# One-hot rows by compare-with-scalar, gated in the same instruction, and a bank that interleaves four tokens

## The chip, the core and the metric

The kernel runs on one core of one Trainium2 chip. A core has five engines that run side by side and wait for one another through semaphores: TensorE (PE in the profile), VectorE (DVE), ScalarE (ACT), GpSimd (POOL) and SyncE (SP), which here issues DMAs. The metric is the device time of one execution in microseconds (us); the median of several runs is given.

## The reference

The program is a two-layer encoder over 2 x 256 = 512 tokens of width 1024. Each layer has a mixer (retention and a gated delta rule), a cross attention and a feed-forward part with 16,384 experts, of which every token uses 128: 8 heads with 16 experts each. Only that last part matters here:

```python
s1, i1 = lax.top_k(sc[:, :, 0], PEER_TOPK)
s2, i2 = lax.top_k(sc[:, :, 1], PEER_TOPK)
cand_s = (s1[..., :, None] + s2[..., None, :]).reshape(t, PEER_HEADS, PEER_TOPK * PEER_TOPK)
cand_i = (i1[..., :, None] * PEER_NKEYS + i2[..., None, :]).reshape(t, PEER_HEADS, PEER_TOPK * PEER_TOPK)
top_s, top_pos = lax.top_k(cand_s, PEER_TOPK)
eidx = jnp.take_along_axis(cand_i, top_pos, axis=-1)
gate = jax.nn.softmax(top_s, axis=-1)
...
a = jax.nn.gelu(jnp.einsum('thkd,td->thk', u, xb).astype(jnp.float32))
wgt = (a * gb).astype(xb.dtype)
return jnp.einsum('thk,thkd->td', wgt, peer_v[eb])
```

The number of an expert is first key x 128 + second key. For three quarters of the tokens the kernel computes all experts densely and multiplies with a gate that is zero where the token didn't choose the expert. Such a token therefore needs a matrix of 128 first keys by 128 second keys in which its 128 chosen places hold their gates. All is fp32.

## The kernel before

Each layer runs as a row of stages with a barrier between them. The gate stage (`gate_stage`) lies between the selection of the experts (`select_stage`) and the expert products (`expert_stage`). It makes the dense gate matrices of 384 tokens and stores them in a DRAM tensor, `dense_gates`, from which the expert stage reads them back.

One token's matrix is one matmul over its 128 slots (the slots lie on the partitions): the stationary operand is the one-hot row of the second key times the gate, the moving operand is the one-hot row of the first key. `SL.idx` holds the two keys of every slot and token, `SL.g` the gates, `res.iota` the numbers 0 to 127.

The tokens go in groups of four (`SUB`), and a group fills one of four PSUM banks (`NR`). 96 groups make up the stage; 16 groups (64 tokens) are a block (`BLK`), and there are six blocks. A group passes through four engines:

- VectorE (L2097) writes the one-hot rows of both keys of the four tokens in one instruction, 1024 elements per partition, an equality of two broadcast operands. It waits until the matmuls of four groups earlier are done (`mm`), since `oh` has four slots.
- GpSimd (L2107, even groups) or ScalarE (L2145, odd groups, one instruction per token) multiplies the second key's rows with the gates into `gh`.
- TensorE (L2121) does the four matmuls into 128 neighbouring columns each; after every second group it adds one step of an "early" product (L2126, one expert tile that this stage computes ahead). An fp32 matmul is recorded as two instructions, so a group shows as 8.
- ScalarE (L2152) copies the bank into the block in SBUF. There the 64 tokens of a block lie side by side for each place of the matrix, so the bank, ordered by token, is turned while it is copied: neighbouring values of the bank go to places 64 values apart.

ScalarE's order is written out by hand: gating of group 1 and 3 of a batch between the copies of the batch before and of this one. At the end of a block it does one gelu (L2171) on the early product, and SyncE stores the block (`store`) and loads the next early tile. Two blocks are in SBUF in turn, `gate_block` and `last_gates`; the last block is stored by the expert stage. The first matmul of a layer also waits for the first early tile (`pu_in`). VectorE and GpSimd run a hardware loop with one batch of four groups in its body.

Of the kernel before, what the change touches and what calls it, by code (L numbers as in the profile page):

```python
# [18 lines left out]
ALU = mybir.AluOpType  # L19
ACT = mybir.ActivationFunctionType  # L20
# [5 lines left out]
P = 128  # L26
# [22 lines left out]
DTOK = DENSE * P  # L49
# [2009 lines left out]
def gate_stage(nc, res, SL, last_block, U, V):  # L2059

    PS = res.PS
    SUB = 4
    NR = 4
    BATCH = SUB * NR
    NBLK = DTOK // BLK
    with Stage(nc, "gate") as st:
        oh = st.sb("one_hots", [P, NR, 2, SUB, P])
        gh = st.sb("gated_one_hots", [P, NR, SUB, P])  # L2070
        gb = [st.sb("block", [P, P, BLK]), last_block]
        ok = st.sem("one_hots_ready")
        gp = st.sem("gated_by_pool")
        ga = st.sem("gated_by_scalar")
        mm = st.sem("four_tokens_done")
        cp = st.sem("bank_free")
        so = [st.sem(f"block{i}_stored") for i in range(2)]
        ahead = st.sem("first_expert_tiles_loaded")
        pu = st.sb("early_u", [P, 2, KC, P])
        pa = st.sb("early_a", [P, 2, DTOK])  # L2080
        pu_in = [st.sem(f"early_u{i}_loaded") for i in range(2)]
        pm = st.sem("early_product_done")
        pg = st.sem("early_gelu_done")
        ps = st.sem("early_a_stored")
        PER = BLK // BATCH
        b = st.block()

        def first(it, q):
            return it * BATCH + q * SUB

        @b.vector
        def _(dve):
            with dve.Fori(0, DTOK // BATCH) as it:
                for q in range(NR):
                    dve.wait_ge(mm, it * NR + q + 1)
                    shape = [P, 2, SUB, P]
                    dve.tensor_tensor(oh[:, q], SL.idx[:, :, bass.ds(first(it, q), SUB)][:, :, :, None].broadcast_to(shape),  # L2097
                                      res.iota[:, None, None, :].broadcast_to(shape), ALU.is_equal).then_inc(ok, 1)

        @b.gpsimd  # L2100
        def _(pool):

            with pool.Fori(0, DTOK // BATCH) as it:
                for q in range(0, NR, 2):
                    g = SL.g[:, bass.ds(first(it, q), SUB)][:, :, None].broadcast_to([P, SUB, P])
                    pool.wait_ge(ok, it * NR + q + 1)
                    pool.tensor_tensor(gh[:, q], oh[:, q, 1], g, ALU.mult).then_inc(gp, 1)  # L2107

        @b.tensor
        def _(pe):  # L2110
            pe.sem_inc(mm, NR)

            def batch(it, half, r):
                for q in range(NR):
                    if q % 2 == 0:
                        pe.wait_ge(gp, it * (NR // 2) + q // 2 + 1)
                    else:
                        pe.wait_ge(ga, it * (NR // 2) + q // 2 + 1)
                    pe.wait_ge(cp, it * NR + q + 1)
                    for k in range(SUB):  # L2120
                        i = pe.matmul(PS[:, q, k * P:(k + 1) * P], gh[:, q, k, :], oh[:, q, 0, k, :],  # L2121
                                      start=True, stop=True)
                    i.then_inc(mm, 1)
                    if q % 2 == 1:
                        k = (r * NR + q) // 2
                        i = pe.matmul(PS[:, 4 + half, 0:DTOK], pu[:, half, k, :], SL.xT[:, k, :],  # L2126
                                      start=k == 0, stop=k == KC - 1)
                        if k == KC - 1:
                            i.then_inc(pm, 1)

            with pe.Fori(0, NBLK // 2) as pair:
                for half in range(2):
                    pe.wait_ge(pu_in[half], 16 * pair + 16)
                    for r in range(PER):
                        batch((pair * 2 + half) * PER + r, half, r)

        @b.scalar
        def _(act):
            act.sem_inc(cp, NR)

            def gate(it, q):

                act.wait_ge(ok, it * NR + q + 1)
                for k in range(SUB):
                    i = act.activation(gh[:, q, k, :], oh[:, q, 1, k, :], ACT.Copy,  # L2145
                                       scale=SL.g[:, bass.ds(first(it, q) + k, 1)])
                i.then_inc(ga, 1)

            def take_out(half, it, r, parts):
                for q in parts:  # L2150
                    act.wait_ge(mm, it * NR + NR + q + 1)
                    act.copy(gb[half][:, :, bass.ds(r * BATCH + q * SUB, SUB)].rearrange("p i t -> p t i"),  # L2152
                             PS[:, q, :].rearrange("p (t i) -> p t i", t=SUB)).then_inc(cp, 1)

            with act.Fori(0, NBLK // 2) as pair:
                for half in range(2):

                    first_it = (pair * 2 + half) * PER
                    gate(first_it, 1)
                    gate(first_it, 3)  # L2160
                    act.wait_ge(so[half], 16 * pair + 16)
                    take_out(half, first_it, 0, (0, 1))
                    with act.Fori(1, PER) as r:
                        it = first_it + r
                        gate(it, 1)
                        take_out(half, it - 1, r - 1, (2, 3))
                        gate(it, 3)
                        take_out(half, it, r, (0, 1))
                    take_out(half, first_it + PER - 1, PER - 1, (2, 3))
                    act.wait_ge(pm, pair * 2 + half + 1)  # L2170
                    act.activation(pa[:, half], PS[:, 4 + half, 0:DTOK], ACT.Gelu_apprx_tanh).then_inc(pg, 1)  # L2171

        @b.sync
        def _(sp):
            for half in range(2):
                sp.sem_inc(so[half], 16)
                sp.dma_start(SL.ur[:, half], U[half]).then_inc(ahead, 16)
                sp.dma_start(SL.vr[:, half], V[half * P:(half + 1) * P, :]).then_inc(ahead, 16)

            def load(i, half):  # L2180
                sp.dma_start(pu[:, half], U[bass.ds(i * GROUP + EARLY_SEL * GROUP + GROUP - 1, 1)]
                             .rearrange("a p k e -> (a p) k e")).then_inc(pu_in[half], 16)

            load(0, 0)
            load(1, 1)

            def store_early(pair, half, more):
                sp.wait_ge(pg, pair * 2 + half + 1)
                sp.dma_start(res.early[bass.ds(pair * 2 + half + EARLY_SEL, 1)].rearrange("a p t -> (a p) t"),
                             pa[:, half]).then_inc(ps, 16)  # L2190
                if more:
                    load(pair * 2 + half + 2, half)

            def store(pair, half):
                sp.wait_ge(cp, NR + (pair * 2 + half + 1) * (BLK // SUB))
                sp.dma_start(res.gates[:, :, bass.ds((pair * 2 + half) * BLK, BLK)].rearrange("a b t -> b a t"),
                             gb[half][:]).then_inc(so[half], 16)

            with sp.Fori(0, NBLK // 2 - 1) as pair:
                for half in range(2):  # L2200
                    store(pair, half)
                    store_early(pair, half, True)
            store(NBLK // 2 - 1, 0)
            store_early(NBLK // 2 - 1, 0, False)
            store_early(NBLK // 2 - 1, 1, False)
            sp.wait_ge(ps, 16 * NBLK)
            sp.wait_ge(ahead, 64)
            sp.wait_ge(so[0], 16 * (NBLK // 2 + 1))
            sp.wait_ge(so[1], 16 * (NBLK // 2))
# [595 lines left out]
```

## Time and profile before

| | before |
|---|---|
| Median of 3 runs | 4379.02 us (4378.94 to 4389.61) |
| Span of the profiled execution, first to last instruction | 4377.0 us |
| Gate stage, first layer: first one-hots to end of the last gelu | 1020.88 to 1183.03 us |
| TensorE busy in the whole span | 3997.6 us (91%) |
| VectorE | 3043.9 us (70%) |
| ScalarE | 1512.5 us (35%) |
| GpSimd | 1384.3 us (32%) |

The profile is one execution. Of it the span is known; what lies around the span is the difference to the measured times. Rows that group instructions give a count, the sum of their busy time and the mean length of one in ns, and then the engine's idle time ahead of them. Rows of the timeline begin with the start in us from the start of the span and the length in us; "x7" means that seven instructions in a row are taken together, from the start of the first to the end of the last, and a bracket holds the idle time ahead and who ended it. Lengths of neighbouring instructions on one engine can overlap, so from a merged row one gets the step from start to start: (length of the row less the length of one) / (count - 1). In windows each engine has its busy time in us and its instructions in brackets, in the order PE, PEld (weight loads), DVE, ACT, POOL, and then the granted TensorE clock (1.00 is 2.4 GHz, half of it 1.2 GHz), the busy share of the DMA engines and GB/s.

### The profile page before, as it was taken

The page shows a single profiled execution, that of the slowest core. Times are in us where ns is not written, and L with a number is a line of the kernel's source. Part 1 is how long each engine was busy: PE and PEld are TensorE (multiplying, and loading weights), DVE is VectorE, ACT ScalarE, POOL GpSimd, SP SyncE. Part 2 cuts the span into 40 slices and gives each one's busy share as a digit, 9 for nine tenths or more (in the row PEclk, how much of TensorE's full clock was granted, in tenths as well). Part 3 has the DMA queues.
Part 4 walks back from the last instruction along what each step waited for, and adds up shares of the span by engine and source line. Part 5 has one row for each costly group of instructions (what it writes and reads, how often), then busy time and mean ns, then how long its engine had stood idle before and what let it go on. Part 6 is the DMA issues. An engine that isn't in the chain of part 4 may idle for free. (4 is left out here: it accounts for less than half of the span.)

```text
span 4377.0 us, 60302 instructions
## 1 busy us (share of the span) xinstructions
PE 3997.6 (91%) x20042; PEld 3424.6 (78%) x20042; DVE 3043.9 (70%) x5075; ACT 1512.5 (35%) x2288; POOL 1384.3 (32%) x952
## 2 busy tenths in 40 slices
PE   8958898997889999999998689989978999999998
PEld 6757787776678888889876587877766788888897
DVE  3378432598878888888733674335977788888887
ACT  2142322116833333333321523222168233333333
POOL 0044212064433333333201332121544333333332
PEclk9979999999999999999999799999999999999999
DMA  3200322223798888888632003222247988888886
GB/s 117 69 10 1 116 77 73 81 86 100 196 322 296 295 300 297 293 302 279 211 107 59 10 1 125 68 82 79 80 123 212 309 300 297 293 300 298 292 283 207
DMA packets 473558, 770.99 MB, mean 176 GB/s; under 512 B 242896, under 2 KB 293840, under 8 KB 473168
## 3 DMA queue, kind: packets, MB, share of 16 engines
q1 hardware_dynamic: 399696, 500.85, 35.1%
q0 software_dynamic: 73728, 268.47, 18.1%
q8 instruction: 70, 1.15, 0.1%
q14 instruction: 64, 0.52, 0.0%
HBM read 706.57 MB, written 62.65 MB: 176 GB/s over the span
## 5 line engine op out<-in xcount | busy, mean ns | idle before, releaser
L2398 POOL DMA_INDIRECT exp_u_gathered<-in_peer_u,row_experts x256 | 400.0, 1562 | 1174.1 <-DVE exp_row_a L2503 1083.3
L125 PE MATMUL banks<-exp_v_hi,exp_w_hi 128*128 128x512 f32 x1536 | 609.0, 397 | 42.9 <-DVE exp_w_lo L2537 42.9
L126 PE MATMUL banks<-exp_v_hi,exp_w_lo 128*128 128x512 f32 x1536 | 603.1, 393 | 0.0
L127 PE MATMUL banks<-exp_v_lo,exp_w_hi 128*128 128x512 f32 x1536 | 600.4, 391 | 0.0
L125 PE MATMUL banks<-act_hi,exp_uT_hi 128*128 128x384 f32 x1632 | 555.1, 340 | 13.2 <-DVE exp_uT_lo L2498 13.2
L127 PE MATMUL banks<-act_lo,exp_uT_hi 128*128 128x384 f32 x1632 | 554.3, 340 | 0.0
L126 PE MATMUL banks<-act_hi,exp_uT_lo 128*128 128x384 f32 x1632 | 554.1, 340 | 0.0
L2498 DVE TENSOR_TENSOR exp_uT_lo<-uT_raw,exp_uT_hi 128x1024 fp32r<-128x1024 f32 x208 | 254.7, 1225 | 250.6 <-ACT exp_uT_hi L2453 250.6
L2460 ACT CAST exp_v_hi<-v_raw 128x1024 fp32r<-128x1024 f32 x256 | 267.4, 1044 | 427.0 <-PE banks L127 412.3
L125 PEld LDWEIGHTS banks<-exp_v_hi,exp_w_hi 128*128 128x128 f32 x1536 | 289.9, 189 | 126.0 <-DVE exp_w_lo L2537 63.6
L127 PEld LDWEIGHTS banks<-exp_v_lo,exp_w_hi 128*128 128x128 f32 x1536 | 290.4, 189 | 62.7
L2511 DVE SCALAR_TENSOR_TENSOR residual<-v_gathered,exp_row_w,residual 128x1024 f32<-128x1024 f32 x256 | 328.3, 1282 | 15.6
L126 PEld LDWEIGHTS banks<-exp_v_hi,exp_w_lo 128*128 128x128 f32 x1536 | 290.2, 189 | 56.3
L2453 ACT CAST exp_uT_hi<-uT_raw 128x1024 fp32r<-128x1024 f32 x208 | 218.2, 1050 | 331.9 <-PE banks L127 319.8
L2524 DVE TENSOR_TENSOR exp_v_lo<-v_raw,exp_v_hi 128x1024 fp32r<-128x1024 f32 x256 | 312.0, 1219 | 14.9 <-ACT exp_v_hi L2460 14.3
L125 PEld LDWEIGHTS banks<-act_hi,exp_uT_hi 128*128 128x128 f32 x1632 | 307.7, 189 | 16.9 <-DVE exp_uT_lo L2498 14.5
L126 PEld LDWEIGHTS banks<-act_hi,exp_uT_lo 128*128 128x128 f32 x1632 | 307.7, 189 | 2.4
L2398 POOL DMA_INDIRECT v_gathered<-in_peer_v,row_experts x256 | 283.4, 1107 | 82.7 <-issue 77.4
L2097 DVE TENSOR_TENSOR gate_one_hots<-slot_keys,iota 128x1024 f32<-128x1024 f32 x192 | 294.4, 1601 | 20.9 <-PE banks L2121 18.0
L127 PEld LDWEIGHTS banks<-act_lo,exp_uT_hi 128*128 128x128 f32 x1632 | 307.6, 188 | 0.0
L2503 DVE CUSTOM_DVE_ANT_0 exp_u_gathered<-exp_u_gathered,rows 128x1024 f32<-128x1024 f32 x256 | 298.0, 1220 | 0.0
L2121 PEld LDWEIGHTS banks<-gate_one_hots,gate_gated_one_hots 128*128 128x128 f32 x1536 | 187.5, 196 | 114.0 <-issue 44.7
(373 smaller groups left out, 8017.5 us busy)
## 6 DMA issues: line engine op xcount, KB each, us to landing
v_raw<-in_peer_v SPq DMA_DIRECT2D x256, 512.0 KB, 5.4
uT_raw<-in_peer_uT SPq DMA_DIRECT2D x208, 512.0 KB, 5.0
exp_gates<-dense_gates SPq DMA_DIRECT2D x256, 192.0 KB, 5.0
win_project_raw<-in_w_in SPq DMA_DIRECT2D x32, 1024.0 KB, 5.5
dense_gates<-gate_block SPq DMA_DIRECT2D x6, 4096.0 KB, 20.8
sel_early_u<-in_peer_uT SPq DMA_DIRECT2D x40, 512.0 KB, 3.5
cross_raw<-in_w_xkv SPq DMA_DIRECT2D x16, 1024.0 KB, 5.0
wpq_project_raw<-in_peer_wq SPq DMA_DIRECT2D x16, 1024.0 KB, 5.1
```

Source lines behind the costliest of these rows:

```text
L125: pe.matmul(out, lhs[0], rhs[0], start=first, stop=False)
L126: pe.matmul(out, lhs[1], rhs[0], start=False, stop=False)
L127: return pe.matmul(out, lhs[0], rhs[1], start=False, stop=last)
L2097: dve.tensor_tensor(oh[:, q], SL.idx[:, :, bass.ds(first(it, q), SUB)][:, :, :, None].broadcast_to(shape), res.iota[:, None, None, :].broa ...
L2121: i = pe.matmul(PS[:, q, k * P:(k + 1) * P], gh[:, q, k, :], oh[:, q, 0, k, :], start=True, stop=True)
L2398: pool.indirect_dma_start(out, None, table, bass.IndirectOffsetOnAxis(SL.row_idx[:, slot:slot + 1], 0)).then_inc(done, 16)
L2453: act.copy(uh[:, slot], ur[:, slot]).then_inc(uho, 1)
L2460: act.copy(vh[:, e], vr[:, e % 2]).then_inc(vho, 1)
L2498: dve.tensor_tensor(ul[:, slot], ur[:, slot], uh[:, slot].bitcast(F32), ALU.subtract).then_inc(ulo, 1)
L2503: dve.tensor_tensor_reduce(out=gu[:, e], in0=gu[:, e], in1=SL.rows[:], scale=1.0, scalar=0.0, op0=ALU.mult, op1=ALU.add, accum_out=ra[:, e ...
L2511: dve.scalar_tensor_tensor(out=X[:, DENSE, :], in0=gv[:, e], scalar=rw[:, e:e + 1], in1=X[:, DENSE, :], op0=ALU.mult, op1=ALU.add).then_in ...
L2524: dve.tensor_tensor(vl[:, e], vr[:, e % 2], vh[:, e].bitcast(F32), ALU.subtract).then_inc(vlo, 1)
```

## The change

VectorE makes both one-hot rows of each token with a compare-with-scalar: `res.iota` against one key per partition. For the second key the same instruction multiplies with the gate, a second scalar per partition. So a group takes eight instructions of 128 elements, and the gating on GpSimd and ScalarE, the buffer `gh` and its semaphores go. The loop on VectorE is written out (no hardware loop), since each instruction names its token's column. TensorE waits for VectorE directly, and writes token `k` of a group into columns k, k+4, k+8, ... of the bank. ScalarE copies a bank in its order, so that runs of four values go to four neighbouring places of the block; its copies now run in one loop over a block's batches.

```diff
-            with dve.Fori(0, DTOK // BATCH) as it:
-                for q in range(NR):
-                    dve.wait_ge(mm, it * NR + q + 1)
-                    shape = [P, 2, SUB, P]
-                    dve.tensor_tensor(oh[:, q], SL.idx[:, :, bass.ds(first(it, q), SUB)][:, :, :, None].broadcast_to(shape),
-                                      res.iota[:, None, None, :].broadcast_to(shape), ALU.is_equal).then_inc(ok, 1)
-
-        @b.gpsimd
-        def _(pool):
-
-            with pool.Fori(0, DTOK // BATCH) as it:
-                for q in range(0, NR, 2):
-                    g = SL.g[:, bass.ds(first(it, q), SUB)][:, :, None].broadcast_to([P, SUB, P])
-                    pool.wait_ge(ok, it * NR + q + 1)
-                    pool.tensor_tensor(gh[:, q], oh[:, q, 1], g, ALU.mult).then_inc(gp, 1)
+            for n in range(DTOK // SUB):
+                q = n % NR
+                dve.wait_ge(mm, n + 1)
+                for k in range(SUB):
+                    t = n * SUB + k
+                    dve.tensor_scalar(oh[:, q, 0, k, :], res.iota[:], SL.idx[:, 0, t:t + 1], None, ALU.is_equal)
+                    i = dve.tensor_scalar(oh[:, q, 1, k, :], res.iota[:], SL.idx[:, 1, t:t + 1], SL.g[:, t:t + 1],
+                                          ALU.is_equal, ALU.mult)
+                i.then_inc(ok, 1)
...
-                    if q % 2 == 0:
-                        pe.wait_ge(gp, it * (NR // 2) + q // 2 + 1)
-                    else:
-                        pe.wait_ge(ga, it * (NR // 2) + q // 2 + 1)
+                    pe.wait_ge(ok, it * NR + q + 1)
                     pe.wait_ge(cp, it * NR + q + 1)
+                    four = PS[:, q, :].rearrange("p (i t) -> p i t", t=SUB)
                     for k in range(SUB):
-                        i = pe.matmul(PS[:, q, k * P:(k + 1) * P], gh[:, q, k, :], oh[:, q, 0, k, :],
+                        i = pe.matmul(four[:, :, k], oh[:, q, 1, k, :], oh[:, q, 0, k, :],
                                       start=True, stop=True)
...
-            def gate(it, q):
-
-                act.wait_ge(ok, it * NR + q + 1)
-                for k in range(SUB):
-                    i = act.activation(gh[:, q, k, :], oh[:, q, 1, k, :], ACT.Copy,
-                                       scale=SL.g[:, bass.ds(first(it, q) + k, 1)])
-                i.then_inc(ga, 1)
-
-            def take_out(half, it, r, parts):
-                for q in parts:
+            def take_out(half, it, r):
+                for q in range(NR):
                     act.wait_ge(mm, it * NR + NR + q + 1)
-                    act.copy(gb[half][:, :, bass.ds(r * BATCH + q * SUB, SUB)].rearrange("p i t -> p t i"),
-                             PS[:, q, :].rearrange("p (t i) -> p t i", t=SUB)).then_inc(cp, 1)
+                    act.copy(gb[half][:, :, bass.ds(r * BATCH + q * SUB, SUB)],
+                             PS[:, q, :].rearrange("p (i t) -> p i t", t=SUB)).then_inc(cp, 1)
...
-                    gate(first_it, 1)
-                    gate(first_it, 3)
                     act.wait_ge(so[half], 16 * pair + 16)
-                    take_out(half, first_it, 0, (0, 1))
-                    with act.Fori(1, PER) as r:
-                        it = first_it + r
-                        gate(it, 1)
-                        take_out(half, it - 1, r - 1, (2, 3))
-                        gate(it, 3)
-                        take_out(half, it, r, (0, 1))
-                    take_out(half, first_it + PER - 1, PER - 1, (2, 3))
+                    with act.Fori(0, PER) as r:
+                        take_out(half, first_it + r, r)
```

On VectorE, at the start of the gate stage, this stands before and now (`gate_one_hots` is `oh`, `slot_keys` is `SL.idx`, `slot_gates` is `SL.g`; ISA and REGISTER_ALU rows are the loop's register work):

```order
-L2093 UNCONDITIONAL_BRANCH
-L2093 ISA
-L2097 ISA
-L2097 TENSOR_TENSOR gate_one_hots<-slot_keys,iota 128x1024
-L2095 REGISTER_ALU
...
+L2095 TENSOR_SCALAR gate_one_hots<-iota,slot_keys 128x128
+L2096 TENSOR_SCALAR gate_one_hots<-iota,slot_keys,slot_gates 128x128
```

The pair of new rows stands 384 times in a layer, four times for each group, where one row stood per group in a loop.

On ScalarE, in the first block's loop of the stage (`gate_gated_one_hots` is `gh`, `gate_block` the block in SBUF):

```order
-L2145 ISA
-L2145 ACTIVATE gate_gated_one_hots<-gate_one_hots,slot_gates 128x128
...
-L2152 COPY gate_block<-banks 128x4x128
...
+L2133 ISA
+L2133 COPY gate_block<-banks 128x128x4
+L2132 REGISTER_ALU
```

The gating between the copies is gone, and the innermost run of a copy is the four tokens, no longer the 128 keys.

## Rows read from the trace of the kernel before

**Rows 1.** Windows, first layer's gate stage: busy us (instructions), clock, DMA share.
```profile
1070.00:1095.00 25.00, 21.37 (x148) 16.99 (x147) 24.85 (x17) 25.00 (x51) 14.95 (x9) 1.00 0.75 197
1095.00:1120.00 25.00, 21.37 (x147) 16.99 (x146) 24.88 (x17) 24.99 (x51) 14.95 (x9) 1.00 0.75 198
```

**Rows 2.** The page's costliest groups: shapes, count, busy us, mean ns, idle.
```profile
L2097 DVE TENSOR_TENSOR gate_one_hots<-slot_keys,iota 128x1024 f32<-128x1024 f32 x192 | 294.4, 1601 | 20.9 <-PE banks L2121 18.0
```

**Rows 3.** Timeline of one cycle: start us, length us, engine, line, count.
```profile
1091.67 1.86 POOL L2107 TENSOR_TENSOR gate_gated_one_hots<-gate_one_hots,slot_gates 128x512 f32<-128x512 f32 x1 [1.25 <-DVE gate_one_hots L2097]
...
1092.78 1.28 ACT L2145 ACTIVATE gate_gated_one_hots<-gate_one_hots,slot_gates 128x128 f32<-128x128 f32 x4
...
1093.66 2.05 PE L2121 MATMUL banks<-gate_one_hots,gate_gated_one_hots 128*128 128x128 f32 x16 [0.42 <-POOL gate_gated_one_hots L2107]
...
1096.78 2.05 PE L2121 MATMUL banks<-gate_one_hots,gate_gated_one_hots 128*128 128x128 f32 x16 [0.42 <-POOL gate_gated_one_hots L2107]
```

**Rows 4.** Line 2097, whole program: ns min/median/max, first and last start.
```profile
L2097 DVE TENSOR_TENSOR gate_one_hots<-slot_keys,iota x192: 1209/1226/2062, 1020.9 to 3353.8; 128x1024 f32<-128x1024 f32 x192
```

**Rows 5.** Timeline of VectorE in the gate stage, first layer.
```profile
1033.82 1.23 DVE L2097 TENSOR_TENSOR gate_one_hots<-slot_keys,iota 128x1024 f32<-128x1024 f32 x1 [7.47 <-PE banks L2121]
1035.53 50.87 DVE L2097 TENSOR_TENSOR gate_one_hots<-slot_keys,iota 128x1024 f32<-128x1024 f32 x33 [0.48 <-PE banks L2121]
...
1162.96 14.82 DVE L2097 TENSOR_TENSOR gate_one_hots<-slot_keys,iota 128x1024 f32<-128x1024 f32 x10 [0.63 <-PE banks L2121]
```

**Rows 6.** Timeline of VectorE in the gate stage, second layer.
```profile
3210.63 1.23 DVE L2097 TENSOR_TENSOR gate_one_hots<-slot_keys,iota 128x1024 f32<-128x1024 f32 x1 [6.87 <-PE banks L2121]
...
3265.43 89.57 DVE L2097 TENSOR_TENSOR gate_one_hots<-slot_keys,iota 128x1024 f32<-128x1024 f32 x58 [0.62 <-PE banks L2121]
```

**Rows 7.** Timeline of ScalarE at the end of the first layer's gate stage.
```profile
1182.52 0.51 ACT L2171 ACTIVATE gate_early_a<-banks 128x384 f32<-128x384 f32 x1
```

**Rows 8.** Timeline, VectorE, selection stage: 128-element operations with constants.
```profile
990.39 0.22 DVE L1938 TENSOR_SCALAR sel_past_row_start<-sel_best_positions_f 128x128 f32<-128x128 f32 x1
...
990.93 0.22 DVE L1938 TENSOR_SCALAR sel_past_row_start<-sel_best_positions_f 128x128 f32<-128x128 f32 x1
```

**Rows 9.** Timeline, VectorE, line 1577: one scalar per partition from memory.
```profile
601.87 0.61 DVE L1577 TENSOR_SCALAR mixer_out<-mixer_out,cross_inverse 128x256 f32<-128x256 f32 x2
```

**Rows 10.** Timeline of VectorE, line 251: the same kind, four times as long.
```profile
16.14 2.08 DVE L251 TENSOR_SCALAR win_norm_xn<-residual,win_norm_rs 128x1024 f32<-128x1024 f32 x3 [1.13 <-POOL win_norm_rs L228]
```

**Rows 11.** Groups by shape, VectorE: lines 1577 and 251, for the length of one.
```profile
L1577 DVE TENSOR_SCALAR mixer_out<-mixer_out,cross_inverse 128x256 f32<-128x256 f32 x32 | 9.9, 350 | 0.6
...
L251 DVE TENSOR_SCALAR win_norm_xn<-residual,win_norm_rs 128x1024 f32<-128x1024 f32 x6 | 4.2, 749 | 2.3 <-POOL win_norm_rs L228 2.3
```

**Rows 12.** Timeline of TensorE where nothing holds it, first layer's gate stage.
```profile
1036.12 1.95 PE L2121 MATMUL banks<-gate_one_hots,gate_gated_one_hots 128*128 128x128 f32 x16
1037.90 0.81 PE L2126 MATMUL banks<-v_gathered,gate_early_u 128*128 128x384 f32 x2
1038.55 1.95 PE L2121 MATMUL banks<-gate_one_hots,gate_gated_one_hots 128*128 128x128 f32 x16
```

**Rows 13.** Groups by shape, ScalarE: 512 elements, copied, scaled, unscaled.
```profile
L2152 ACT COPY gate_block<-banks 128x512 f32 x72 | 70.1, 1075 | 0.0
...
L1119 ACT COPY mixer_out<-banks 128x512 f32<-128x512 f32 x48 | 28.1, 586 | 95.6 <-PE banks L1077 95.6
...
L570 ACT ACTIVATE retc_y<-delta_rows,retc_taps 128x512 f32<-128x512 f32 x24 | 17.3, 721 | 0.6 <-DMA retc_taps<-in_gdn_conv 0.6
L575 ACT ACTIVATE delta_rows<-retc_y 128x512 f32<-128x512 f32 x24 | 15.1, 630 | 8.6 <-DVE retc_y L512 8.1
```

**Rows 14.** DMA issues: the stores of whole gate blocks, KB each, us to landing.
```profile
dense_gates<-gate_block SPq DMA_DIRECT2D x6, 4096.0 KB, 20.8
```

**Rows 15.** Windows of 25 us in the delta stage and in the selection stage.
```profile
290.00:315.00 25.00, 18.07 (x135) 17.13 (x134) 10.38 (x21) 9.45 (x17) 12.75 (x10) 0.90 0.00 1
...
840.00:865.00 25.00, 25.00 (x108) 16.64 (x106) 24.63 (x177) 6.38 (x11) 0.00 (x0) 1.00 0.28 95
```

More of the change, by code:

```diff
@@ L2069, in gate_stage @@
         oh = st.sb("one_hots", [P, NR, 2, SUB, P])
-        gh = st.sb("gated_one_hots", [P, NR, SUB, P])
         gb = [st.sb("block", [P, P, BLK]), last_block]
         ok = st.sem("one_hots_ready")
-        gp = st.sem("gated_by_pool")
-        ga = st.sem("gated_by_scalar")
         mm = st.sem("four_tokens_done")
```

## The prediction

> **What bounds the kernel now.** The change touches one stage, the gates, which runs twice (once per layer), so I read that stage alone. First the windows: in 25 us of its steady part ScalarE is busy for 25.00 us, VectorE for 24.85 and TensorE for 21.37, at a granted clock of 1.00 [rows 1]. Three engines are close to full, and freeing one of them is worth nothing unless the other two get faster as well. Then the timeline: TensorE starts a new cycle of two groups (eight tokens) at 1093.66 and 1096.78, so 3.12 us per cycle, 1.56 us per group of four tokens, and what ends its wait is GpSimd's gating [rows 3]. Over the long run VectorE is what counts the time: its 5th group starts at 1033.82 and its 96th ends at 1162.96 + 14.82 = 1177.78, so 92 groups take 143.96 us, **1.565 us each** [rows 5]. In the second layer it is 3210.63 to 3265.43 + 89.57 = 3355.00, **1.569 us each** [rows 6]. The first four groups go ahead while the stage waits for a load; they cost nothing now, and won't after the change either.
>
> Why is VectorE at 1.57? Its one instruction per group takes 1226 ns in the median, 1209 at best, yet 2062 at worst and 1601 in the mean [rows 2, 4]. It is long whenever GpSimd's gating of 1.86 us [rows 3] runs beside it. That is an inference from the spread; the timeline doesn't name the resource.
>
> TensorE by itself would be faster. Where nothing holds it, it begins a cycle at 1036.12 and the next at 1038.55 [rows 12]: 2.43 us for two groups, **1.215 us per group**. So 1.215 is the floor that the stage can reach by relieving VectorE and ScalarE.
>
> **The change, part by part.** *GpSimd and ScalarE lose the gating.* GpSimd has nothing left in this stage, so VectorE no longer competes with it. ScalarE keeps one copy per group, now out of a bank where the four values of one place lie side by side and into runs of four. That copy lies between 586 ns (512 elements, dense on both sides) and today's 1075 ns (every value to a place of its own) [rows 13]. Even the upper end is under every cadence considered below, so it is hidden, and only the last copy of a layer counts, in the tail.
>
> *VectorE gets eight instructions per group in place of one.* This is the term that decides. The old instruction compares 1024 elements at about one per cycle (1226 ns for 1024). The new ones are compare-with-scalar, and rows of this kind run at twice that pace: 749 ns for 1024 elements and 350 for 256 [rows 11] is 399 ns for 768 elements, 0.52 ns each. So 1024 elements would need only 532 ns in all; but there are eight fixed parts to pay. What counts is not the length of one but the step from start to start, since they overlap:
> - with constants, 128 elements: four steps from 990.39 to 990.93 [rows 8], 135 ns each, of which 128 x 0.52 = 67 ns are elements and 68 are fixed;
> - with one scalar per partition read from memory, 256 elements: two take 0.61 us and one 0.350 [rows 9, 11], a step of 260 ns; 1024 elements: three take 2.08 and one 0.749 [rows 10, 11], a step of (2.08 - 0.749)/2 = 666 ns. Taking off the elements (133 and 533) leaves 127 and 133 ns fixed. So a scalar from memory adds about 63 ns to the step, whatever the length. At 128 elements I take 131 + 67 = **198 ns**.
>
> Four of the eight have one such scalar (the key); the other four have two (key and gate). No row shows two. The bounds: the second scalar comes free, 198 ns, or it costs as much again, 198 + 63 = 261 ns. I see no reason why it should cost less than nothing. I take 261: the first one adds a full fixed 63 ns at both lengths, which looks like a read that the stream has to wait for, and a second read in line is the nearer case. ScalarE's scaling from memory behaves likewise, 721 against 630 ns, +91 [rows 13], but there too with one scalar.
>
> The Trainium skill (page "ScalarE: Activation LUTs", section "What ACT_TABLE_LOAD costs") says that on ScalarE each per-partition operand adds about 93 ns, each, which the +91 of this trace bears out for one; about VectorE it says nothing. By that rule carried over, the second scalar is not free and the sum is the one I take.
>
> So a group costs VectorE 4 x 198 + 4 x 261 = **1.836 us**, against 1.565 now, and 4 x 198 x 2 = 1.584 if the second scalar is free. VectorE is then the only engine above 1.215, and it has no other work. TensorE waits for it, and behind the waiting matmuls only the early product stands, one per two groups.
>
> *TensorE writes every fourth column.* Its count of matmuls is the same, 16 recorded instructions per two groups, 1.95 us, the last one 275 ns of it long, so about 0.112 us apart (1.95 - 0.275 = 1.675 over 15) [rows 12]. No row of this kernel shows a matmul that writes with a step. Lower bound: no dearer, 0.112. Upper bound: twice, 0.224. It becomes the bound only above (1.836 - 0.32)/8 = 0.19 us, since 0.32 us of a group (half of 2.43 less 16 x 0.112) go to the early product. I take it as hidden.
>
> *VectorE's loop is written out, 768 instructions.* Fetching them might stall. The selection stage is written out too and runs 177 instructions in 25 us with VectorE busy for 24.63 of them [rows 15]; here 25 us hold 25/1.836 x 8 = 109. I cost it at nothing; the bound is a few waits of about a us per layer.
>
> *The stores.* A block of 16 groups is stored in 20.8 us [rows 14]; 16 x 1.836 = 29.4 us hide that more easily than today's 25.
>
> *The tail of a layer.* From the end of VectorE's last one-hots to the end of the last gelu it takes 1182.52 + 0.51 - 1177.78 = 5.25 us now [rows 5, 7], through gating, matmuls, copy and gelu. Without gating it is 7 x 0.112 + 0.275 = 1.06 us of matmuls, a copy of 0.6 to 1.07 and 0.51 of gelu: 2.2 to 2.6. I take a gain of 2.8 us per layer.
>
> **The sum.** First layer 92 x (1.836 - 1.565) = 24.9, second 92 x (1.836 - 1.569) = 24.6, less 2 x 2.8: +43.9 us. The profiled execution has a span of 4377.0 us; the median of the runs is 4379.0, 2.0 us more, and the 43.9 go on top of it: **4423 us**, 1.0% slower.
>
> **The rivals.**
> - *Second scalar free (4376.5 us, no change).* 92 x (1.584 - 1.565) + 92 x (1.584 - 1.569) = 3.1, less 5.6 of tails: -2.5 us. For it speaks that both scalars could be fetched in one go; nothing in the trace decides.
> - *Scalars cost nothing in small operations, faster (4329 us).* At 135 ns a step VectorE would need 1.08 us per group, less than TensorE's 1.215. Then the next late thing is the store, 20.8 us per 16 groups, 1.30 each: 92 x (1.30 - 1.567) = -24.6 per layer, about -50 in all, since that end is set by the store and not by the tail. Against it stand rows 9 to 11, at two lengths. The Trainium skill ("VectorE: DVE Perf Modes", section "The TRN2 errata — SBUF-src ops pay a fixed extra latency per instruction") gives 58 cycles plus the elements over the pace, whatever the operands; its section also advises large tiles. By its formula, an estimate, the step is 127 ns and this rival wins; rows 8 agree with it at 135, rows 9 and 10 do not.
> - *Matmuls slowed by their stepped writes (4473 us, slower still).* At 0.224 us apart a group takes 8 x 0.224 + 0.32 = 2.11 us: 92 x (2.11 - 1.567) x 2 = 100, less 5.6, +94. It decides from 0.19 us on, 1.7 times today's. Against it: 128 columns in 0.112 us at 2.4 GHz are about two cycles a column, so there may be slack in the writing. The Trainium skill ("PSUM — Partial Sum Buffer", section "Specifications (TRN2)") says that any non-contiguous pattern there slows matmuls significantly; no row here shows it, and it names no factor.
> - *TensorE's clock falls (4532 us).* With VectorE at 1.836 TensorE idles more, and its busy share goes from 21.37 of 25 us towards 18. One window with 18.07 us busy was granted 0.90 [rows 15]. If the clock stayed at 1.2 GHz, a group would take 2.43 us, 92 x 0.86 x 2 = 159 less 5.6, +153. A lasting fall is unlikely: at that clock TensorE has no idle time left, and four buffered groups swallow a short one.
> - *It doesn't do what it says.* ScalarE's copy may stay at 1075 ns; that changes nothing, as shown.
>
> **How the numbers follow.** Forecast (4423) 0.55; second scalar free (4376.5) 0.23; scalars free (4329) 0.06; stepped writes (up to 4473) 0.11; clock 0.05. The range takes in the first two with the errors of their steps (5 ns a step is 8 x 0.005 x 184 = 7 us) and the lower part of the stepped writes: **4370 to 4445 us**; 0.2 stay outside. The forecast's own range is 4416 to 4431. This kernel can be measured to about 0.3% (13 us). Faster by more: 0.06 and a little of the second case, 0.08. Same: 0.20. Slower: 0.72.
>
> **What would show it.** In the new profile VectorE's groups must show about 283 ns (rows 11 less 128 or 896 elements) for one scalar and about 345 for two; two equal lengths mean the second is free. VectorE should be nearly full in the stage, GpSimd empty, ScalarE under 60%, and TensorE's waits ended by VectorE. If TensorE is full instead, see whether its instructions are 0.112 us apart. The stage should grow by about 22 us per layer and nothing else should move. Wrong would be: an average step of 200 ns or less, or stepped writes at over 0.19 us.

## The result, and the profile of the changed kernel

| | before | changed |
|---|---|---|
| median of the runs timed side by side, us | 4384.32 | 4438.06 |
| ratio (95% interval) | 1 | 1.0102 (1.0075 to 1.013) |
| forecast | | 4423, range 4370 to 4445 |
| span of the profiled execution, us | 4377.0 | 4436.5 |
| gate stage, first one-hots to last gelu, us (layer 1 / 2) | 162.2 / 162.0 | 180.2 / 181.2 |

The changed kernel is 1.0% slower, which is the forecast's sign and size. The two gate stages are 37.3 us longer together (1039.29 to 1219.48 us and 3241.27 to 3422.50 in the changed kernel). The spans differ by more, 59.5 us. In all nine profiled executions the delta stage, whose code the change leaves alone, takes either 157 to 159 us or 172 to 174 us, layer by layer (from the first to the last instruction on its tiles, `dlta`). The profiled execution of the changed kernel has one long one, the one of before none. So gate stages are compared with gate stages below. The medians carry a scatter of some 15 us: that of the kernel before came out between 4379 and 4395 us from one set of runs to another.

First the windows of the changed kernel in the steady part (columns as in [rows 1]: length, then PE, PEld, DVE, ACT and POOL busy us with instructions, clock, DMA share, GB/s):

```profile
1095.00:1120.00 25.00, 20.42 (x126) 14.78 (x125) 25.00 (x112) 8.66 (x15) 0.00 (x0) 1.00 0.61 162
1120.00:1145.00 25.00, 20.41 (x126) 14.77 (x125) 25.00 (x112) 8.66 (x15) 0.00 (x0) 1.00 0.61 163
```

Set beside [rows 1]: VectorE is full, 112 instructions in 25 us, which is 14 groups. ScalarE has fallen from 25 us to 8.66 and GpSimd from 14.95 to nothing. TensorE is at 20.4, at an unchanged clock of 1.00. The DMA share went down with the pace, from 0.75 to 0.61. Two engines were relieved, and the one that now does their gating sets the time.

The groups by line over the whole program (busy us and mean ns of one, then idle time ahead):

```profile
L2096 DVE TENSOR_SCALAR gate_one_hots<-iota,slot_keys,slot_gates 128x128 f32<-128x128 f32 x768 | 267.6, 348 | 0.0
L2095 DVE TENSOR_SCALAR gate_one_hots<-iota,slot_keys 128x128 f32<-128x128 f32 x768 | 221.3, 288 | 10.1 <-PE banks L2110 8.8 <-PEq L2102 1.4
L2133 ACT COPY gate_block<-banks 128x512 f32 x96 | 56.2, 585 | 163.8 <-PE banks L2110 163.8
```

Line 2095 is the compare with one scalar (the key), line 2096 the one with two (key and gate). Their mean lengths differ by 60 ns. VectorE waits 10.1 us in both layers together, all at the stage's start. The copy of a bank is at 585 ns, where [rows 13] had 1075.

The timeline of VectorE in the first layer, at the 5th group, in the middle and at the end (start us, length us):

```profile
1050.51 0.28 DVE L2095 TENSOR_SCALAR gate_one_hots<-iota,slot_keys 128x128 f32<-128x128 f32 x1 [3.89 <-PE banks L2110]
...
1100.02 0.35 DVE L2096 TENSOR_SCALAR gate_one_hots<-iota,slot_keys,slot_gates 128x128 f32<-128x128 f32 x1
1100.27 0.29 DVE L2095 TENSOR_SCALAR gate_one_hots<-iota,slot_keys 128x128 f32<-128x128 f32 x1
1100.47 0.35 DVE L2096 TENSOR_SCALAR gate_one_hots<-iota,slot_keys,slot_gates 128x128 f32<-128x128 f32 x1
...
1216.74 0.35 DVE L2096 TENSOR_SCALAR gate_one_hots<-iota,slot_keys,slot_gates 128x128 f32<-128x128 f32 x1
```

The steps are what counts: a pair takes 0.45 us (1100.02 to 1100.47), of which the two-scalar one takes 0.25 (to 1100.27) and the one-scalar one 0.20. From the 5th group to the end it is 1216.74 + 0.35 - 1050.51 = 166.58 us for 92 groups, **1.811 us per group** where [rows 5] gave 1.565. In the second layer (3252.94 to 3420.12) it is 1.817, against 1.569 [rows 6].

What TensorE waits for in the first layer's stage, up to 1210 us (us in total, times, longest):

```profile
PEld banks L2110 <- DVE gate_one_hots L2096: 61.2, 84, 0.8
...
PE banks L2110 <- DVE gate_one_hots L2096: 27.3, 42, 0.7
```

Both its weight loads and its matmuls wait for line 2096, VectorE's last instruction of a group, where [rows 3] had GpSimd's gating.

### The profile page after: what moved, and what is told of

It is laid out like the page before. It is cut to its first block and busy times, and to the rows that moved or that the text cites. A ratio compares the mean times of both kernels' runs of the same rounds, so it can differ in the third digit from the quotient of the medians.

```text
span 4436.5 us, 60078 instructions
## 1 busy us (share of the span) xinstructions
PE 4031.1 (91%) x20042; PEld 3434.5 (77%) x20042; DVE 3112.2 (70%) x6419; ACT 1331.3 (30%) x1904; POOL 1203.3 (27%) x856
## 5 line engine op out<-in xcount | busy, mean ns | idle before, releaser
L125 PE MATMUL banks<-act_hi,exp_uT_hi 128*128 128x384 f32 x1632 | 554.6, 340 | 11.2 <-DVE exp_uT_lo L2471 11.2
L2110 PEld LDWEIGHTS banks<-gate_one_hots 128*128 128x128 f32 x1536 | 189.4, 194 | 151.7 <-DVE gate_one_hots L2096 127.5
L2110 PE MATMUL banks<-gate_one_hots 128*128 128x128 f32 x1536 | 223.1, 290 | 78.6 <-DVE gate_one_hots L2096 56.6
```

The lines of the kernel that those rows point to most:

```text
L125: pe.matmul(out, lhs[0], rhs[0], start=first, stop=False)
L2110: i = pe.matmul(four[:, :, k], oh[:, q, 1, k, :], oh[:, q, 0, k, :], start=True, stop=True)
```

## Experiments

**One scalar per instruction.** The changed kernel with the gate taken out of the second-key instruction:

```diff
-                    i = dve.tensor_scalar(oh[:, q, 1, k, :], res.iota[:], SL.idx[:, 1, t:t + 1], SL.g[:, t:t + 1],
-                                          ALU.is_equal, ALU.mult)
+                    i = dve.tensor_scalar(oh[:, q, 1, k, :], res.iota[:], SL.idx[:, 1, t:t + 1], None, ALU.is_equal)
```

> The changed kernel with the gate left out of the second key's instruction, so that all eight instructions of a group read one scalar from memory and the dense gates are ones and zeros. Theory (the stage is paced by VectorE, and each scalar read from memory adds about 62 ns to an instruction's step): lengths fall from 348 to about 288 ns, the group from 1.81 to 8 x 0.196 = 1.57 us, each gate stage by 92 x 0.24 = 22 us, the whole by 44 us, to within 5 us of the kernel before. Rival (TensorE's stepped writes pace the stage): the time stays that of the changed kernel, within 5 us.

Measured: 4395.07 us, ratio 0.9995 (0.9967 to 1.0023) to the kernel before; 1.579 and 1.582 us per group; stages of 159.8 and 159.7 us. Its groups in the first layer, up to 1180 us, and one window:

```profile
L2095 DVE TENSOR_SCALAR gate_one_hots<-iota,slot_keys 128x128 f32<-128x128 f32 x345 | 93.7, 272 | 7.3 <-PE banks L2109 6.5 <-PEq L2101 0.7
L2096 DVE TENSOR_SCALAR gate_one_hots<-iota,slot_keys 128x128 f32<-128x128 f32 x345 | 93.6, 271 | 0.0
```

```profile
1095.00:1120.00 25.00, 21.81 (x144) 17.27 (x144) 25.00 (x129) 9.81 (x17) 0.00 (x0) 1.00 0.75 196
```

VectorE is still full, now with 129 instructions instead of 112 in 25 us: eight equal steps of 0.197 us. The whole loss of the change sits in the gate's part of that one instruction. Eight instructions with one scalar each cost 1.58 us, nearly what the one wide compare cost beside GpSimd's gating, 1.57.

**The second operation with a constant.** The run above takes out the multiplication and the second scalar at once, so it can't say which of them costs. Here the multiplication stays, by a constant:

```diff
-                    i = dve.tensor_scalar(oh[:, q, 1, k, :], res.iota[:], SL.idx[:, 1, t:t + 1], SL.g[:, t:t + 1],
+                    i = dve.tensor_scalar(oh[:, q, 1, k, :], res.iota[:], SL.idx[:, 1, t:t + 1], 1.0,
                                           ALU.is_equal, ALU.mult)
```

> The changed kernel with the gate in the second operation of the second-key instruction replaced by the constant 1.0: the instruction still compares and then multiplies, but reads one scalar from memory and not two (the gates are left out of the computation). The run with one-scalar instructions throughout took away the multiplication and the second scalar together, so it can't tell which of them costs the 60 ns. Theory: it is the read of the scalar. Then this instruction has the length of the one-scalar compare (271 to 288 ns), the cadence is about 1.58 us per group and the time within 6 us of the kernel before. Rival: it is the second arithmetic step. Then the length stays at 330 to 348 ns, the cadence at 1.81 us per group and the time 37 to 54 us above the kernel before.

Measured: 4390.81 us, ratio 1.001 (0.9985 to 1.0035); 1.568 and 1.572 us per group. Its two lines over the whole program (ns: min/median/max):

```profile
L2095 DVE TENSOR_SCALAR gate_one_hots<-iota,slot_keys x768: 276/294/320, 1039.0 to 3370.9; 128x128 f32<-128x128 f32 x192
```

```profile
L2096 DVE TENSOR_SCALAR gate_one_hots<-iota,slot_keys x768: 277/294/321, 1039.2 to 3371.1; 128x128 f32<-128x128 f32 x192
```

Compare alone and compare with multiplication are equally long, 294 ns, and the step is the same. The multiplication adds nothing here; it is the second value per partition, taken from memory, that costs.

**Without the interleaving.** The changed kernel with matmuls that write 128 neighbouring columns, as before, and the copy that turns them:

```diff
-                    four = PS[:, q, :].rearrange("p (i t) -> p i t", t=SUB)
                     for k in range(SUB):
-                        i = pe.matmul(four[:, :, k], oh[:, q, 1, k, :], oh[:, q, 0, k, :],
+                        i = pe.matmul(PS[:, q, k * P:(k + 1) * P], oh[:, q, 1, k, :], oh[:, q, 0, k, :],
...
-                    act.copy(gb[half][:, :, bass.ds(r * BATCH + q * SUB, SUB)],
-                             PS[:, q, :].rearrange("p (i t) -> p i t", t=SUB)).then_inc(cp, 1)
+                    act.copy(gb[half][:, :, bass.ds(r * BATCH + q * SUB, SUB)].rearrange("p i t -> p t i"),
+                             PS[:, q, :].rearrange("p (t i) -> p t i", t=SUB)).then_inc(cp, 1)
```

> The changed kernel with the bank ordered by token again: TensorE writes 128 neighbouring columns, ScalarE turns the bank while it copies, as in the kernel before. Theory (VectorE paces): VectorE's step stays 1.81 us per group, ScalarE's copy goes back from 585 to about 1070 ns and stays hidden, the tail of a layer grows by 0.5 us: within 5 us of the changed kernel, about 45 us over the kernel before. Rival (stepped writes slow TensorE, and that costs the time): faster than the changed kernel by more than 20 us.

Measured: 4439.01 us, ratio 1.0085 (1.0058 to 1.0113); 1.816 and 1.817 us per group. ScalarE's copy, first layer, and the steady window:

```profile
L2132 ACT COPY gate_block<-banks 128x512 f32 x48 | 49.7, 1046 | 61.7 <-PE banks L2109 61.7
```

```profile
1095.00:1120.00 25.00, 20.41 (x126) 14.78 (x125) 25.00 (x112) 14.86 (x15) 0.00 (x0) 1.00 0.62 163
```

The copy costs 1046 ns instead of 585, ScalarE is busy for 14.86 us instead of 8.66, and VectorE has the same 112 instructions in the same 25 us. In this kernel the interleaved bank buys 0.29 us once per layer, in the tail: from VectorE's end to the end of the last gelu it is 2.68 us here and 2.39 in the changed kernel.

**The interleaving alone**, put into the kernel before (the gating stays on GpSimd and ScalarE):

```diff
-                        i = pe.matmul(PS[:, q, k * P:(k + 1) * P], gh[:, q, k, :], oh[:, q, 0, k, :],
+                        i = pe.matmul(PS[:, q, :].rearrange("p (i t) -> p i t", t=SUB)[:, :, k], gh[:, q, k, :], oh[:, q, 0, k, :],
...
-                    act.copy(gb[half][:, :, bass.ds(r * BATCH + q * SUB, SUB)].rearrange("p i t -> p t i"),
-                             PS[:, q, :].rearrange("p (t i) -> p t i", t=SUB)).then_inc(cp, 1)
+                    act.copy(gb[half][:, :, bass.ds(r * BATCH + q * SUB, SUB)],
+                             PS[:, q, :].rearrange("p (i t) -> p i t", t=SUB)).then_inc(cp, 1)
```

> The kernel before with the interleaved bank alone; one-hots by broadcast and gating by GpSimd and ScalarE as before. Theory (before the change VectorE, lengthened by GpSimd beside it, paces the stage at 1.56 us per group): ScalarE falls from 25.00 of 25 us busy to about 19, the group stays at 1.56 us, the whole within 8 us of the kernel before. Rival (ScalarE paced the stage before): the group falls towards 1.3 us, where the stores of 20.8 us per 16 groups take over, about 45 to 50 us faster than the kernel before.

Measured: 4393.13 us, ratio 0.9991 (0.9963 to 1.0019); 1.560 us per group in both layers. Window, and VectorE's group in the first layer up to 1180 us:

```profile
1095.00:1120.00 25.00, 21.64 (x146) 16.85 (x147) 25.00 (x17) 18.52 (x50) 14.86 (x8) 1.00 0.75 195
```

```profile
L2097 DVE TENSOR_TENSOR gate_one_hots<-slot_keys,iota 128x1024 f32<-128x1024 f32 x88 | 135.4, 1610 | 8.8 <-PE banks L2121 7.9 <-DVE row_experts L2053 0.8
```

ScalarE, which [rows 1] showed busy for 25.00 of 25 us, has 6.5 us to spare here and the pace is as it was. It was full because it had just enough to do, not because it set the time. VectorE's compares keep their mean of 1.6 us.

**GpSimd left out.** The kernel before with the interleaved bank and no gating by GpSimd:

```diff
-        @b.gpsimd
-        def _(pool):
...
-                    pool.tensor_tensor(gh[:, q], oh[:, q, 1], g, ALU.mult).then_inc(gp, 1)
...
-                        pe.wait_ge(gp, it * (NR // 2) + q // 2 + 1)
+                        pe.wait_ge(ok, it * NR + q + 1)
```

> The kernel before with the interleaved bank, and with GpSimd's gating of the even groups left out (those groups' tokens are stored ungated; ScalarE still gates the odd groups). Theory: VectorE paced the kernel before at 1.56 us per group only because GpSimd's tensor operations lengthened its 1,024-element comparisons from 1.21 us to up to 2.06 us. With GpSimd idle their mean should fall from 1,601 ns to about 1,215 ns in every row, VectorE should no longer be busy for all of each stretch, and the stage should be paced by what comes next, the stores at about 1.30 us per group (20.8 us for 16 groups): about 112 groups x 0.26 = 25 to 30 us less in each layer, a ratio of about 0.988 against the kernel before. Rival: the comparisons are long for another reason (TensorE's reads of the one-hot tiles, the stores), and their mean stays at about 1,600 ns, the cadence at 1.56 us and the time within 5 us of the kernel before.

Measured: 4367.72 us, ratio 0.9945 (0.9916 to 0.9973); stages of 145.7 and 145.3 us; 1.402 and 1.405 us per group. VectorE's line over the whole program, then its timeline around one stall, then TensorE's wait there:

```profile
L2096 DVE TENSOR_TENSOR gate_one_hots<-slot_keys,iota x192: 1215/1224/1227, 1037.0 to 3337.6; 128x1024 f32<-128x1024 f32 x192
```

```profile
1074.05 16.95 DVE L2096 TENSOR_TENSOR gate_one_hots<-slot_keys,iota 128x1024 f32<-128x1024 f32 x14 [0.31 <-PE banks L2111]
1095.60 1.23 DVE L2096 TENSOR_TENSOR gate_one_hots<-slot_keys,iota 128x1024 f32<-128x1024 f32 x1 [4.60 <-PE banks L2111]
1097.25 1.23 DVE L2096 TENSOR_TENSOR gate_one_hots<-slot_keys,iota 128x1024 f32<-128x1024 f32 x1 [0.42 <-PE banks L2111]
1098.78 18.25 DVE L2096 TENSOR_TENSOR gate_one_hots<-slot_keys,iota 128x1024 f32<-128x1024 f32 x15 [0.31 <-PE banks L2111]
```

```profile
1093.45 2.00 PE L2111 MATMUL banks<-gate_one_hots 128*128 128x128 f32 x8 [3.42 <-DMA gate_early_u<-in_peer_uT]
```

The compares take 1.22 us in every single case, where [rows 4] ran from 1209 to 2062 ns and the run with the interleaving alone had a mean of 1610. So GpSimd's work beside them was what stretched them, and VectorE with GpSimd, not ScalarE, paced the kernel before. The expected gain came only in part: 16.5 us per layer and not 25 to 30. Between stalls a group now takes 18.25/15 = 1.217 us. But once per two blocks TensorE waits for a tile of the early product, and VectorE loses 4.6 us behind it. The load of that tile ends the wait, and the load itself is issued late, behind a store. SyncE's queue on the same stretch:

```profile
1069.53 0.42 SPq L2186 DMA_DIRECT2D dense_gates<-gate_block  x1
1070.15 18.65 SPq L2179 DMA_DIRECT2D early_activations<-gate_early_a  x1
1089.09 0.35 SPq L2171 DMA_DIRECT2D gate_early_u<-in_peer_uT  x1
```

The issue of the small store (line 2179) takes 18.65 us behind the store of the block, where it takes 0.33 at its shortest. The load follows at 1089.09, as the block's store is about to land (1090.55), and lands at 1093.19; TensorE starts at 1093.45. So a store and a load in line set this wait. What an earlier load would give no run shows.

**Gating split between ScalarE and VectorE.** Odd groups: the wide compare, gated by ScalarE. Even groups: a wide compare for the first key and four two-scalar instructions for the second. GpSimd idle, bank interleaved:

```diff
+                if q % 2:
...
+                else:
+                    shape = [P, SUB, P]
+                    dve.tensor_tensor(oh[:, q, 0], SL.idx[:, 0, t:t + SUB][:, :, None].broadcast_to(shape),
+                                      res.iota[:, None, :].broadcast_to(shape), ALU.is_equal)
+                    for k in range(SUB):
+                        i = dve.tensor_scalar(oh[:, q, 1, k, :], res.iota[:], SL.idx[:, 1, t + k:t + k + 1],
+                                              SL.g[:, t + k:t + k + 1], ALU.is_equal, ALU.mult)
```

> Interleaved bank, GpSimd idle, work split by what each part was seen to cost: in odd groups VectorE makes both keys' rows with one broadcast comparison of 1024 elements (step 1.14 us without GpSimd beside it) and ScalarE gates the four tokens; in even groups VectorE makes the first key's rows with one broadcast comparison of 512 elements (about 0.60) and the gated second key's rows with four two-scalar instructions of 0.257. Theory: (1.14 + 0.60 + 1.03)/2 = 1.385 us per group, over the 1.215 of TensorE and the 1.30 of the stores, so 92 x (1.567 - 1.385) = 17 us less per layer than the kernel before: 4345 where that has 4379, 0.8% faster. Rival (the broadcast comparison stays long without GpSimd, at a mean of 1.6 us): 1.61 us per group, no faster than the kernel before.

Measured: **4361.01 us, ratio 0.9914 (0.9886 to 0.9943)** to the kernel before; stages of 146.0 and 148.3 us; faster than both. Its window and VectorE's timeline:

```profile
1095.00:1120.00 25.00, 23.63 (x167) 20.11 (x166) 24.85 (x54) 20.09 (x55) 0.00 (x0) 1.00 0.83 216
```

```profile
1099.48 1.22 DVE L2097 TENSOR_TENSOR gate_one_hots<-slot_keys,iota 128x1024 f32<-128x1024 f32 x1
1100.62 0.69 DVE L2101 TENSOR_TENSOR gate_one_hots<-slot_keys,iota 128x512 f32<-128x512 f32 x1
1101.22 1.11 DVE L2104 TENSOR_SCALAR gate_one_hots<-iota,slot_keys,slot_gates 128x128 f32<-128x128 f32 x4
1102.25 1.22 DVE L2097 TENSOR_TENSOR gate_one_hots<-slot_keys,iota 128x1024 f32<-128x1024 f32 x1
```

Two groups take 1102.25 - 1099.48 = 2.77 us, 1.385 each in the steady part (1.413 and 1.433 over all 92, with stalls at the starts of blocks). The four two-scalar instructions take 1.03 us here (1101.22 to 1102.25), 0.257 each, the same as in the changed kernel. Paid for half of the groups only, and with GpSimd's stretching gone, they are a gain: 2.77 us for two groups, against 3.12 [rows 3].

**The changed kernel once more**, unaltered, against the kernel before.

> The changed kernel once more, unaltered, in more executions. Its gate stages are together 37 us longer than those of the kernel before in the profiled executions; the difference of the medians was 54 us over four executions each. Theory: nothing but the gate stage differs, and the rest is the delta stage's scatter, which falls on either kernel; the difference over more executions then comes out at 37 to 46 us (a ratio of 1.0085 to 1.0105). Rival: something outside the gate stage costs another 15 us or so in the changed kernel; then it stays above 50 us.

Measured: 4432.58 against 4387.05 us, +45.5, ratio 1.0098 (1.0069 to 1.0126). The interval, about +30 to +55 us, would still leave room for the rival; the stages don't. In its profiled execution both delta stages take 159.3 us, 2.0 more each than in the one shown of before. The span is 4416.0 us, 39.0 above the 4377.0 of before, and the gate stages are 181.4 us each, 38.7 more in sum. With the delta stages' 4.0 that is 42.7, so all other stages together are 3.7 us shorter: nothing outside the gate stage costs 15 us.

## Why the prediction was right, point by point

- *VectorE as the bound, and the path* (right). VectorE full, GpSimd empty, ScalarE at 35%, TensorE's waits ended by VectorE: all four marks are in the windows and waits of the changed kernel.
- *The step of the one-scalar compare* (right). Forecast 198 ns; measured 1.579/8 = 197 in the run with one scalar throughout.
- *The second scalar* (the choice was right, its size 4 ns too high). The forecast took 261 ns out of 198 to 261. Measured: a group of 1.811 is 0.453 per pair, less 0.197 leaves 0.256. So the second scalar adds 59 ns to the step, much as the first adds 62 (197 against the 135 of [rows 8]). The forecast's reason, a second read in line, has its support in the run with a constant: same arithmetic, no read, no cost. How the engine makes these reads no run shows.
- *The cadence* (slightly over-sized). 1.836 was forecast, 1.811 and 1.817 measured: 92 x (0.025 + 0.019) = 4.0 us less than the sum had.
- *The tail* (right). From the end of VectorE's work (1216.74 + 0.35) to the end of the last gelu, in the timeline of ScalarE,

```profile
1218.43 0.58 ACT L2133 COPY last_gates<-banks 128x512 f32 x1 [1.22 <-PE banks L2110]
1218.99 0.49 ACT L2144 ACTIVATE gate_early_a<-banks 128x384 f32<-128x384 f32 x1
```

  it is 1219.48 - 1217.09 = 2.4 us, against 5.25: a gain of 2.86, forecast 2.8.
- *The sum.* 92 x (0.246 + 0.248) less 2 x 2.86 is 39.7 us, and the stages grew by 37.3 (38.7 in the second execution). The remaining 2.4 us are at the stage's start, where the 5th group comes 11.2 and 11.7 us after the first in the changed kernel and 12.9 and 12.3 in the one before. In the second execution, with its own 1.813 us per group, the remainder is 0.8. The forecast's +43.9 is 5 to 7 us too much for the stage. That the differences of the medians lie above it (+45.5 and +53.7) does not make it too small: they carry the delta stage's scatter, and the 4438 measured lies above the forecast's own range of 4416 to 4431. How close the total came owes something to that scatter; the stage is the better test.
- *Stepped writes* (right to take as hidden). TensorE where nothing holds it, first layer of the changed kernel:

```profile
1052.38 1.95 PE L2110 MATMUL banks<-gate_one_hots 128*128 128x128 f32 x16
1054.17 0.81 PE L2115 MATMUL banks<-v_gathered,gate_early_u 128*128 128x384 f32 x2
1054.82 1.95 PE L2110 MATMUL banks<-gate_one_hots 128*128 128x128 f32 x16
```

  Sixteen matmuls in 1.95 us and a cycle of 1054.82 - 1052.38 = 2.44: within 0.01 us what [rows 12] show for neighbouring columns. The rival at 0.224 us apart is excluded. The Trainium skill's rule ("PSUM — Partial Sum Buffer", section "Specifications (TRN2)") that a non-contiguous pattern slows matmuls significantly is not borne out by these 128-column float32 writes at every fourth place.
- *Small operations at their plain pace, 4329 us* (excluded). The Trainium skill's 58 cycles plus the elements over the pace ("VectorE: DVE Perf Modes", section "The TRN2 errata — SBUF-src ops pay a fixed extra latency per instruction") gave an estimate of 127 ns a step. Measured are 197 with one scalar from memory and 256 with two; the form with constants [rows 8] is the only one near it. The time named for this rival is probably too low as well: in the run without GpSimd VectorE needs 1.217 us per group between stalls, and the stage came to 1.402 per group, not to the 1.30 of the stores alone.
- *The clock* (right). 1.00 in the steady windows shown, with TensorE busy for 20.4 of 25 us.
- *Costs taken at nothing* (right). The written-out loop leaves no idle time in VectorE: 25.00 of 25 us. The copy is hidden at 585 ns and, in the kernel without the interleaving, at 1046.

## What to carry to other kernels

When three engines are nearly full, ask which of them stretches and which merely keeps up; here relieving ScalarE changed nothing and silencing GpSimd changed a good deal. Price a small instruction by the step from start to start, and count its scalars from memory: at 128 elements each one added about 60 ns to 135, so eight small instructions with twelve scalars lost to one wide compare, gated by other engines, although they run at twice its pace per element. Work moved off a neighbour costs on the engine that takes it: moving GpSimd's half of the gating to VectorE gained 0.9%, moving all of it lost 1.0%.

## What the hardware showed that was not expected

**Length is not cost.** In the second execution of the changed kernel the same instructions are longer in the record and no slower. Whole program, ns min/median/max:

```profile
L2096 DVE TENSOR_SCALAR gate_one_hots<-iota,slot_keys,slot_gates x768: 338/388/448, 1022.8 to 3399.4; 128x128 f32<-128x128 f32 x192
```

VectorE's timeline, early and in the middle of the first layer:

```profile
1034.84 0.28 DVE L2095 TENSOR_SCALAR gate_one_hots<-iota,slot_keys 128x128 f32<-128x128 f32 x1 [4.96 <-PE banks L2110]
1035.04 0.34 DVE L2096 TENSOR_SCALAR gate_one_hots<-iota,slot_keys,slot_gates 128x128 f32<-128x128 f32 x1
1035.30 0.28 DVE L2095 TENSOR_SCALAR gate_one_hots<-iota,slot_keys 128x128 f32<-128x128 f32 x1
...
1100.24 0.34 DVE L2095 TENSOR_SCALAR gate_one_hots<-iota,slot_keys 128x128 f32<-128x128 f32 x1
1100.44 0.40 DVE L2096 TENSOR_SCALAR gate_one_hots<-iota,slot_keys,slot_gates 128x128 f32<-128x128 f32 x1
1100.69 0.34 DVE L2095 TENSOR_SCALAR gate_one_hots<-iota,slot_keys 128x128 f32<-128x128 f32 x1
```

The lengths grow from 0.34 to 0.40 us (line 2096) while the pair's step stays at 0.45 to 0.46. The difference between the two lines, 60 ns, stays as well. Why they grow is open.

**VectorE and GpSimd stretch each other, by part of a length.** GpSimd's gating in the kernel before (ns min/median/max):

```profile
L2107 POOL TENSOR_TENSOR gate_gated_one_hots<-gate_one_hots,slot_gates x96: 1040/1859/1862, 1022.5 to 3354.0; 128x512 f32<-128x512 f32 x96
```

Its shortest is 1.04 us, and two compares alone take 2 x 1.217 = 2.43. The cycle of [rows 3] was 3.12: longer than 2.43, shorter than the 3.47 of the two in line. The Trainium skill ("SBUF — State Buffer", section "Who interferes with whom") says that a VectorE instruction with two inputs in SBUF contends with a GpSimd instruction that reads SBUF, and calls the contention an exclusive lock. The direction agrees; the price here is 0.69 us per gating, not its full 1.04.

**The delta stage's two rhythms look like the same effect.** VectorE's masking in the first layer's delta stage, of the kernel before (157.3 us in all) and then of the changed one (173.9 us):

```profile
L1128 DVE TENSOR_TENSOR dlta_T<-dlta_T,level_masks 128x512 f32<-128x512 f32 x24 | 23.6, 983 | 2.4 <-ACT dlta_T L1111 2.4
```

```profile
L1128 DVE TENSOR_TENSOR dlta_T<-dlta_T,level_masks 128x512 f32<-128x512 f32 x24 | 33.9, 1415 | 2.4 <-ACT dlta_T L1111 2.4
```

The same 24 instructions take 983 or 1415 ns in the mean, 10.4 of the 16.6 us. GpSimd works beside them with instructions of the same kind. That the two engines fall into one of two phases is an inference; no run here set the phase, and what picks it is open. Most of the scatter of this kernel's time goes with it: without its two gate stages the span is 4053 us in both executions with no long delta stage, 4068 to 4077 in the six with one, and 4091 in the one with two.
